# Taps and the next head's preparation dealt anew over the levels, and the decays' mask and beta moved into the exponent

## What was changed

Three things are altered together. The next head's preparation and the taps are dealt anew over the half levels: `sumsq_k`, `decay`, `decay_win` and `kk` stand half a level earlier, the taps of k at levels 1a, 1c and 2a in place of 2a, 2c and 3a, and those of v and q from 3c on; VectorE forms the coupling matrix at chain step 6a (behind level 5a), ahead of that step's tap. The fills of the third head are dealt anew with the same sum, 88. And the mask and beta go into the exponent: a product of the identity with a mask of 0 and -30000 opens the sum of the decays in each bank, and ln(beta) is the bias of the exponential, which now takes one instruction a block of 128 columns, for the bias differs from block to block. GpSimd's masked beta and its multiplication of `gam` are gone.

```diff
@@ -41,6 +41,7 @@
 RING = 5
+MASKED = 30000.0
 PIECES = 4
@@ -70,7 +71,7 @@
 CHAIN_STEPS = ["chain0"] + [f"chain{c}{ac}" for c in range(1, 8) for ac in "ac"]
-PREP_AT = {"level3c": "sumsq_k", "level4a": "decay", "level4c": "decay_win", "level5a": "kk", "level6a": "sumsq_q"}
+PREP_AT = {"level3a": "sumsq_k", "level3c": "decay", "level4a": "decay_win", "level4c": "kk", "level6a": "sumsq_q"}
 PREP = tuple(PREP_AT.values())
@@ -78,15 +79,16 @@
     (10, 10, 10, 10, 10, 8, 10, 8, 8, 6, 4, 4, 6),
-    (10, 10, 10, 8, 8, 4, 8, 6, 8, 6, 2, 4, 4),
+    (10, 10, 10, 10, 10, 6, 8, 6, 6, 4, 2, 3, 3),
     (6, 6, 6, 6, 4, 4, 0, 0, 0, 0, 0, 0, 0),
...
-TAPS = {"level2a": "kk", "level2c": "k", "level3a": "k", "level4a": "vv", "level4c": "qq", "level5a": "vvqq"}
-SILU_K_AT, SILU_QV_AT = "level3a", "level5a"
+TAPS = {"level1a": "kk", "level1c": "k", "level2a": "k", "level3c": "v", "level4a": "vqq", "level4c": "vqq", "level5a": "v"}
+SILU_K_AT, SILU_QV_AT = "level2a", "level5a"
+COUPLING_AT = CHAIN_STEPS[11]
 STEPS = []
@@ -186,7 +188,7 @@
         fin_lhs = sb("fin_lhs", [P, HALF])
-        beta_m = sb("beta_m", [P, SEQ])
+        shifts = sb("shifts", [P, (LEVELS + 1) * P])
         gam = sb("gam", [P, SEQ])
@@ -236,10 +238,12 @@
         m_tri = sb("m_tri", [P, 2, CH], BF16)
-        m_strict = sb("m_strict", [P, 2, P], BF16)
+        m_strict = sb("m_strict", [P, 2, P], F32R)
+        ident_r = sb("ident_r", [P, P], F32R)
+        lnb = sb("lnb", [P, HEADS, TT])
         m_ge = sb("m_ge", [P, P], BF16)
         col_i, row_i, xor_i = (start[:, n * P:(n + 1) * P].bitcast(I32) for n in range(3))
-        shift_i = beta_m[:, 0:(LEVELS + 1) * P].bitcast(I32).rearrange("p (l n) -> p l n", n=P)
+        shift_i = shifts[:, :].bitcast(I32).rearrange("p (l n) -> p l n", n=P)
         wba = t1[:, 0:KT * 8].rearrange("p (k n) -> p k n", k=KT)
@@ -297,8 +301,8 @@
             sumsq_mm lnk lnq rk_done rq_done kn_done qn_done right_done decay_mm decay_win_mm gam_exp gwin_exp
-            gamb_done gti_done kk_mm l_done b0_done x0_done v_T_mm vb_done k_T_mm kd_done
-            qk_mm aqk_done qg_done x0T_mm y0_evac s_mm t1_evac xt_mm rhs_done lhs_done own_set own_done tri_done fin_dve fin_mm fin_act beta_tabs beta_m_done y_mm y_upd
+            beta_floor gti_done kk_mm l_done b0_done x0_done v_T_mm vb_done k_T_mm kd_done
+            qk_mm aqk_done qg_done x0T_mm y0_evac s_mm t1_evac xt_mm rhs_done lhs_done own_set own_done tri_done fin_dve fin_mm fin_act beta_tabs lnb_done y_mm y_upd
             m_mm m_evac_act m_evac_dve ks_mm right_made s_upd_mm s_upd o_mm o_evac
@@ -530,24 +534,8 @@
-            def masked_beta(h):
-
-                pool_.wait_ge(S["sc_dve"], 6)
-                pool_.wait_ge(S["consts_done"], 4)
-                if h:
-                    pool_.wait_ge(S["gamb_done"], h)
-                for odd in range(2):
-                    pool_.tensor_tensor(b3(beta_m[:, halfc(odd)]), bc(even_odd(beta[:, h, :])[:, odd, :], P),
-                                        bm(m_strict[:, odd, :], TT // 2), ALU.mult).then_inc(S["beta_m_done"], 1)
-
             def decays(h):
-                pool_.wait_ge(S["gam_exp"], 2 * (h + 1))
-                pool_.wait_ge(S["beta_m_done"], 2 * (h + 1))
-                for n in range(PIECES):
-                    c = piece(n)
-                    last = pool_.tensor_tensor(gam[:, c], gam[:, c], beta_m[:, c], ALU.mult)
-                last.then_inc(S["gamb_done"], 1)
                 pool_.wait_ge(S["gwin_exp"], h + 1)
@@ -567,7 +555,6 @@
             make_slab_lo(3)
-            masked_beta(0)
             right_sides(0)
@@ -609,7 +596,6 @@
                             right_sides(h + 1)
-                            masked_beta(h + 1)
                         elif step == "decay_win":
@@ -689,6 +675,8 @@
             act.activation(sc[:, 3, :, :], sc[:, 4, :, :], ACT.Ln).then_inc(S["sc_act"], 1)
+            act.wait_ge(S["beta_floor"], 1)
+            act.activation(lnb[:, :, :], lnb[:, :, :], ACT.Ln).then_inc(S["lnb_done"], 1)
@@ -731,8 +719,12 @@
                         act.wait_ge(S["kn_done"], h + 1)
+                    act.wait_ge(S["lnb_done"], 1)
                     for half in range(2):
-                        act.activation(gam[:, halfc(half)], bank(PREP_BANKS[half]), ACT.Exp).then_inc(S["gam_exp"], 1)
+                        for b in range(TT // 2):
+                            last = act.activation(gam[:, halfc(half)][:, blk(b)], bank(PREP_BANKS[half])[:, blk(b)], ACT.Exp,
+                                                  bias=lnb[:, h, 2 * b + half:2 * b + half + 1])
+                        last.then_inc(S["gam_exp"], 1)
                 elif step == "decay_win":
@@ -919,6 +911,9 @@
             dve.tensor_tensor(m_strict[:, 1, :], row_i[:, :], col_i[:, :], ALU.is_lt).then_inc(S["consts_done"], 1)
+            dve.wait_ge(S["consts_done"], 4)
+            dve.tensor_scalar(m_strict[:, :, :], m_strict[:, :, :].bitcast(F32), -1.0, MASKED, ALU.add, ALU.mult)\
+               .then_inc(S["consts_done"], 1)
             dve.tensor_tensor(m_ge[:, :], row_i[:, :], col_i[:, :], ALU.is_ge).then_inc(S["cmp_done"], 1)
@@ -954,7 +949,7 @@
                        .then_inc(S["consts_done"], 1)
-                dve.wait_ge(S["consts_done"], 4 + PG)
+                dve.wait_ge(S["consts_done"], 6 + PG)
                 dve.tensor_tensor(pool_bias[:, :], cols[:, COL_POOL_B:COL_POOL_B + PG],
@@ -967,6 +962,7 @@
             dve.wait_ge(S["ident_done"], 2)
+            dve.tensor_copy(ident_r[:, :], ident[:, :]).then_inc(S["consts_done"], 1)
             for k in range(KT):
@@ -1047,6 +1043,7 @@
             dve.wait_ge(S["sc_dve"], 7)
+            dve.tensor_scalar(lnb[:, :, :], beta[:, :, :], 1e-37, None, ALU.max).then_inc(S["beta_floor"], 1)
             dve.tensor_tensor(sc[:, 5, :, :], sc[:, 2, :, :], sc[:, 5, :, :], ALU.subtract).then_inc(S["sc_dve"], 1)
@@ -1086,7 +1083,7 @@
                 elif step == "kk":
-                    dve.wait_ge(S["gamb_done"], h + 1)
+                    dve.wait_ge(S["gam_exp"], 2 * (h + 1))
                     lmat = lmats[h % 2]
@@ -1241,10 +1238,13 @@
                             chain(h - 1, step)
-                        if h + 1 < HEADS:
-                            conv_taps(dve, h + 1, due, taken)
-                        due = ""
-                    elif step in PREP and h + 1 < HEADS:
+                        if step == COUPLING_AT and h + 1 < HEADS:
+                            prep(h + 1, "kk")
+                        if step != "chain0":
+                            if h + 1 < HEADS:
+                                conv_taps(dve, h + 1, due, taken)
+                            due = ""
+                    elif step in PREP and step != "kk" and h + 1 < HEADS:
                         prep(h + 1, step)
@@ -1477,6 +1477,7 @@
                     pe.wait_ge(S["mask_done"], 1)
+                    pe.wait_ge(S["consts_done"], 6)
                     if h:
@@ -1485,7 +1486,8 @@
                         o, m = bank(PREP_BANKS[half]), (tri, suf)[half]
-                        pe.matmul(o, m[:, :], right_hi[:, halfc(half)], start=True, stop=False)
+                        pe.matmul(o, ident_r[:, :], bm(m_strict[:, half, :], TT // 2), start=True, stop=False)
+                        pe.matmul(o, m[:, :], right_hi[:, halfc(half)], start=False, stop=False)
                         last = pe.matmul(o, m[:, :], right_lo[:, halfc(half)], start=False, stop=True)
```

## What the kernel has to compute

```python
G = jnp.cumsum(g, axis=-1)
diff = G[..., :, None] - G[..., None, :]
gamma = jnp.exp(jnp.where(incl, diff, -jnp.inf))
kk = jnp.einsum('bhnid,bhnjd->bhnij', k, k)
a_mat = jnp.where(strict, kk * beta[..., :, None] * gamma, 0.0) + jnp.eye(CHUNK, dtype=q.dtype)
...
sol = lax.linalg.triangular_solve(a_mat, rhs, left_side=True, lower=True, unit_diagonal=True)
```

## Baseline

| | before |
|---|---|
| time, median of 3 runs | 425.27 us (422.95 to 426.78) |
| profiled execution, its own time | 426.0 us |
| span of its slowest core (core 0) | 424.3 us; the other cores 415.2 to 421.7 us |
| mean granted TensorE clock | 0.923 on core 0, 0.932 to 0.947 on the others |
| TensorE busy | 379.4 us, 89% of the span |
| VectorE busy | 240.5 us, 57% |
| ScalarE busy | 173.9 us, 41% |
| GpSimd busy | 149.2 us, 35% |
| chain that ended last | TensorE 65%, VectorE 13%, issue 7%, DMA 7%, ScalarE 5%, GpSimd 2% |

### One profiled run, no edit

How to read it: one execution, slowest core, us unless ns; L and a number is a source line. 1 busy time by engine, 2 the same in 40 slices (tenths; PEclk the granted TensorE clock), 3 DMA queues, 4 the chain that set the end, 5 groups by cost and what they waited for, 6 DMA issues and landing times.

```text
span 424.3 us, 7393 instructions; the slowest of 8 cores (415.2 to 424.3 us)
## 1 busy us (share of the span) xinstructions
PE 379.4 (89%) x2922; PEld 324.1 (76%) x2922; DVE 240.5 (57%) x509; ACT 173.9 (41%) x301; POOL 149.2 (35%) x157
## 2 busy tenths in 40 slices
PE   0799997989699998998978798989999999999994
PEld 0557865867577676876878687989999999999993
DVE  5997997575856669466864546424433333323333
ACT  2873365155440545306433043215443444344444
POOL 9323356731709026420310420002444333444340
PEclk9999999899999999899979989999888888888988
DMA  7931100005500021000499802500897777878001
GB/s 201 312 127 52 50 2 21 30 0 163 235 2 2 2 99 51 2 2 0 141 305 323 322 3 67 185 0 2 297 287 267 253 271 273 282 283 294 26 0 50
DMA packets 13170, 56.02 MB, mean 132 GB/s; under 512 B 1744, under 2 KB 3024, under 8 KB 10064
## 3 DMA queue, kind: packets, MB, share of 16 engines
q1 hardware_dynamic: 12848, 55.40, 37.9%
q10 hardware_dynamic: 288, 0.16, 0.3%
HBM read 55.03 MB, written 0.52 MB: 131 GB/s over the span
## 4 chain that ended last, share of the span: by engine, by line
PE 65%; DVE 13%; issue 7%; DMA 7%; ACT 5%; POOL 2%; SPq 0%; DVEq 0%; ACTq 0%; POOLq 0%
PE ps L1751 22%; PE ps L1451 14%; DMA stage<-in_w_in 4%; PE ps L1567 3%; PE ps L1729 3%; DMA big<-in_xT 3%; PE ps L1731 3%; PE ps L1733 3%; DVE rstd_row L965 2%; DVE kv L398 2%; PE ps L1525 2%; PE ps L1377 2%; PE ps L1409 2%; PE ps L1537 1%; PE ps L1468 1%
## 5 line engine op out<-in xcount | busy, mean ns | idle before, releaser
L1751 PEld LDWEIGHTS ps<-kv,ring 128*128 128x128 f32 x704 | 95.3, 216 | 1.7
L1751 PE MATMUL ps<-kv,ring 128*128 128x130 f32 x704 | 95.4, 302 | 0.0
L624 POOL TENSOR_TENSOR slab_lo<-ring,slab_hi 128x1024 fp32r<-128x1024 f32 x22 | 51.9, 2358 | 107.0 <-ACT slab_hi L871 107.0
L1290 DVE SCALAR_TENSOR_TENSOR raw<-ps,cols,raw 128x128 f32<-128x128 f32 x88 | 30.9, 351 | 71.2 <-ACT raw L881 69.7
L1451 PE MATMUL ps<-xw_hi,slab_hi 128*128 128x512 f32 (+1 forms) x120 | 49.3, 411 | 0.0
L1451 PE MATMUL ps<-xw_hi,slab_lo 128*128 128x512 f32 (+1 forms) x120 | 48.0, 400 | 0.0
L1451 PE MATMUL ps<-xw_lo,slab_hi 128*128 128x512 f32 (+1 forms) x120 | 47.7, 398 | 0.0
L881 ACT ACTIVATE raw<-ps,cols 128x128 f32<-128x128 f32 x44 | 20.1, 457 | 52.1 <-PE ps L1751 52.1
L513 POOL TENSOR_TENSOR slab_lo<-stage,slab_hi 128x256 fp32r<-128x256 f32 x24 | 18.4, 797 | 57.9 <-ACT slab_hi L640 57.9
L785 ACT ACTIVATE t<-ps 128x256 f32<-128x256 f32 x24 | 9.2, 384 | 59.4 <-PE ps L1377 59.1
L1451 PE MATMUL ps<-xwn,stage 128*128 128x146 f32 x176 | 28.2, 310 | 5.3 <-DMA stage<-in_w_in 5.3
(11 more groups left out here) (307 smaller groups left out, 707.7 us busy)
## 6 DMA issues: line engine op xcount, KB each, us to landing
ring<-in_w_up SPq DMA_DIRECT2D x22, 1024.0 KB, 7.2
ring<-in_w_down SPq DMA_DIRECT2D x22, 512.0 KB, 8.1
stage<-in_w_in SPq DMA_DIRECT2D x20, 512.0 KB, 5.6
big<-in_xT SPq DMA_DIRECT2D x8, 512.0 KB, 12.7
big<-in_w_out SPq DMA_DIRECT2D x1, 2560.0 KB, 13.1
big<-in_w_out SPq DMA_DIRECT2D x1, 1024.0 KB, 5.3
xwn<-in_xT SPq DMA_DIRECT2D x1, 520.0 KB, 3.7
big<-in_w_out SPq DMA_DIRECT2D x1, 512.0 KB, 3.9
```

The lines of the kernel that those rows point to most:

```text
L624: pool_.tensor_tensor(down_lo[:, g % 2, :], ring_down(g), down_hi[:, g % 2, :].bitcast(F32), ALU.subtract)\
L1290: dve.scalar_tensor_tensor(y, bank(up_bank(g, e))[:, LEAD - tap:WIN - tap], cols[:, c + LEAD - tap:c + LEAD - tap + 1], y, ALU.mult, ALU.add)\
L1751: last = pe.matmul(bank(up_bank(g, e))[:, 0:WIN], ring_up(g)[:, e, k, :], h2[:, k, :], start=(k == 0), stop=(k == KT - 1))
```

## Measured

Run time went down by 3.1%.

The changed kernel takes 412.4 us (median of 4 runs) against 424.8 us for the kernel before: the ratio is 0.9692, with a 95% interval of 0.9642 to 0.9742. Some executions are slower because the cores of one die show a lower granted clock (432.2 us, one of the four here); the medians in this document include them, the ratios are of the other runs alone. The gain is 12.4 us where 6.5 us were forecast (418.8 us, from the 425.3 us known then).

What follows compares the result with a forecast made beforehand. TensorE was taken to bound the kernel where the change acts. Gains 5.0 + 1.5 + 2 + 1 - 2 = 7.5 us, less about 1 us for new waits, gave 418.8 us, range 412 to 425.5 us.

Steps and rivals of the forecast that it cites:

- the list of what could be won: TensorE's waits: 5.0 us behind the copy into the inverse, 1.8 us behind the keys' square, 5.3 us behind input weights.
- I expect the 5.0 us to go: TensorE's wait behind the copy into the inverse (L1216): all 5.0 us go, with the multiplication out and preparation asked for earlier.
- The forecast's own example, the second head: GpSimd multiplies decays by masked beta for 4.80 us, VectorE's coupling matrix and the copy follow, TensorE waits 1.83 us.
- The wait for the square of the keys: TensorE's wait behind the square of the next head's keys: about 1.5 us of the 1.8 us go.
- The lower clock: TensorE behind such waits: granted clock 0.83 over 9 us behind the longest, some 1.5 us lost; 2 us for both.
- Two identity products a head: Added on TensorE: two products of 512 columns a head, about 0.5 us a head, 2 us in all.
- 1 us of the 5.3 us for the weights: Third head's dense work dealt earlier, so the prefetch behind the last split slab starts about half a level earlier: 1 us.
- 1 us for new waits: Taken off the sum: taps now stand in levels 1 and 2, where VectorE also evacuates keys and values; about 1 us.
- The counter-case of the forecast: Earlier taps hold up levels 1 and 2, longer exponentials hold kk: 3 to 4 us waits in three heads; 430 us.

## Looking back

### Why the forecast had the direction right and half the size

Main cause. The change makes the kernel 12.4 us faster (424.8 to 412.4 us, ratio 0.969), and most of that comes from the new places: with these alone, GpSimd's masked beta and multiplication kept, the ratio is 0.974; with the mask and beta in the exponent alone it is 0.992. In the kernel before, TensorE waited in each of the first two heads for a copy into the inverse that stood on VectorE behind the next head's coupling matrix. With the changed order VectorE forms that matrix ahead of its last tap, decays and keys' products are asked for half a level earlier, and the wait falls from 5.0 to 0.3 us. The clock of TensorE, which fell to its lower level behind the longer of these waits on all eight cores, stays at 1.00 in the first two heads of that measurement.

The step that failed is the list of what could be won. The forecast read TensorE's waits from 100 us on and put all that lies ahead of it at nothing. Ahead of 100 us the change gained 1.9 us of start-up, 1.0 us of waiting for the square of the keys, and a fall of the clock at the first head's start, at 73.8 to 77.3 us on the slowest core, that had cost about 1.7 us (3.5 us at a clock of 0.52 instead of 1.00, an estimate). That is 4.6 of the 5.9 us by which the gain was larger than forecast.

Point by point, as the forecast's sum had it:

- "The change takes the multiplication out [...] I expect the 5.0 us to go": the size is right (5.0 to 0.3 us), the reason half of it. With the multiplication alone out, 2.6 us stay, for four taps of 4.4 us in all stand ahead of the coupling on VectorE. With the multiplication kept and the places new, only 0.8 us stay, for it ends 4.4 us before VectorE asks. Each of two things held the copy, and the later of the two set the wait. The forecast's own example, the second head, was misread: there VectorE was busy with its taps until the multiplication ended and did not wait for it, and in the first head it waited 1.33 us of TensorE's 3.2 us.
- The wait for the square of the keys, 1.8 us of which 1.5 should go: the kernel before has 2.8 us of it in its whole trace, all gone. The list from 100 us on left out the first, 1.0 us, which ended at 94 us.
- The lower clock, counted at 2 us for both waits: for these two waits the size is about right. Behind the 3.2 us wait the clock fell on all eight cores, which cost 1.7 us on six and 3.4 us on two (estimates from how long it stayed at half); behind the 1.8 us wait it fell on one core of eight. What the term lacked is the fall at the first head's start. In the stretch from the first head's transposes to the second's TensorE's busy time on the slowest core fell from 42.6 to 40.0 us while it took on 0.5 us of products, so the clock gave back about 3.1 us there. Before, the stretch lasted 49.9 to 50.0 us on the three cores with a mean clock of 0.90, 48.7 to 49.2 us on the three with 0.93 and 47.1 to 47.5 us on the two with 0.96, which had no fall at the head's start; now it lasts 42.2 us on all eight, at 1.00. On the slowest core the parts fit: waits of 3.2 and 1.0 us, two falls of 1.7 us, less 0.5 us of products, are 7.1 us, and the stretch got 7.0 us shorter. Why the fall at the start went is shown only in part: in eight profiles of the kernels it came on 25 of the 38 cores on which TensorE waited (0.5 to 1.2 us) before the first head's transposes, and on 5 of the 26 on which it did not, as none of the eight did after the change. The changed kernel has it on two of eight cores of the third chip, where the stretch lasts 44.6 and 45.2 us.
- The start-up, not in the sum at all: 1.9 us. GpSimd's masked beta stretched VectorE's instructions on the way to the keys' sum (one from 0.12 to 0.76 us, a tap from 1.27 to 1.91 us). With a masked beta kept on GpSimd and the rest changed, the start-up goes back from 35.2-35.8 to 37.3 us.
- Two identity products a head, 2 us in all: right as far as seen. They start 0.23 us apart from their neighbours, which makes 1.8 us for eight, and head 2 takes 50.04 us with the whole change against 49.80 us with the places alone: there the exponent costs more than it brings.
- 1 us of the 5.3 us for the weights: the wait is 5.3 us still. The third and fourth heads gained 1.6 us together, where head 1 gained 7.0 and head 2 2.5 us. They are held by the order of transfers: with the MLP's first weights fetched later the slab waits go (5.5 to 0.2 us), and 7.6 us of waiting for the output projection's weights come in their place.
- 1 us for new waits: 0.3 us (the wait for the transposed keys went from 0.6 to 0.9 us). The counter-case of the forecast, a new wait of 3 to 4 us in each of three heads, did not come about; with the keys' taps alone moved, the same wait is 2.6 us, so the place was named rightly. On the chip where that was measured the whole change has 1.9 us of it, so how much there is differs from chip to chip or core to core; that was not taken apart.

The medians of the stretches add up to 1.9 + 7.0 + 2.5 + 1.6 = 13.0 us; the median span of the eight cores fell by 11.3 us (417.4 to 406.1 us), for medians of single stretches need not add up to that of the whole. What is not settled: how the 2.6% of the places divide between the coupling ahead of the taps, the half level of the preparation and the third head's fills. With the keys' taps early alone the kernel gains 0.5%, so most is in these three together, if the parts add.

### What to carry to other kernels

When an in-order engine is named as the last releaser, list everything that it does between its last free moment and the awaited instruction, and what each of these waits for; here taking out one of two holders took away half of the wait. Look also whether the engine sat idle at all before the awaited instruction. Moving the request earlier often removes a wait without making the slow work any shorter, and it can be tried by itself. Price a wait of TensorE with the clock behind it, by comparing cores at different granted clocks on the same stretch. And list the waits and the clock from the first instruction on, not only where the change seems to act.

### What the runs showed of the hardware

A wait of 3.2 us was followed by the lower clock, on all eight cores; one of 1.8 us in the next head was so on one core of eight. TensorE's timeline of the kernel before, in head 1:

```profile
111.06 0.40 PE L1451 MATMUL ps<-xw_lo,slab_hi 128*128 128x512 f32 x1
111.30 0.40 PE L1451 MATMUL ps<-xw_hi,slab_hi 128*128 128x512 f32 x1
114.91 0.66 PE L1367 MATMUL ps<-ident,inv 128*128 128x128 f32 x2 [3.21 <-DVE inv L1216]
...
117.16 0.63 PE L1451 MATMUL ps<-xw_lo,slab_hi 128*128 128x512 f32 x1
117.59 0.63 PE L1451 MATMUL ps<-xw_hi,slab_hi 128*128 128x512 f32 x1
```

A product of 512 columns starts 0.24 us after its neighbour ahead of the wait, and 0.43 us after it behind: the levels of 2.4 and 1.2 GHz. The Trainium skill, page "TensorE: Matmul & The Clock Gate", Part 1, has 215.7 ns start to start for products of 512 columns on a warm array and 426.7 ns on a cold one; the trace agrees on the second and is a little above the first.

GpSimd's elementwise work costs VectorE time even where nothing waits for its result: a small VectorE instruction went from 0.12 to 0.80 us and one from 0.18 to 1.04 us beside it. The Trainium skill, page "GPSIMD Engine Reference", Key points, says that the two share SBUF interfaces, with contention for VectorE instructions with two SBUF inputs or in a 2-port mode; the stretched TENSOR_TENSOR, with two inputs in SBUF, fits that, and the evacuation from PSUM behind it kept its 0.30 us. Whether the stretched TENSOR_SCALAR, with one input, ran in such a mode no trace here shows.

The MLP ran at two speeds on different chips. Its products of 512 columns in the kernel before, on the first chip:

```profile
347.02 0.43 PE L1729 MATMUL ps<-slab_hi,rwin_hi 128*128 128x512 f32 x1
347.29 0.43 PE L1731 MATMUL ps<-slab_hi,rwin_lo 128*128 128x512 f32 x1
```

and those of the changed kernel on the third, 0.23 us apart instead of 0.27:

```profile
337.05 0.39 PE L1731 MATMUL ps<-slab_hi,rwin_hi 128*128 128x512 f32 x1
337.28 0.40 PE L1733 MATMUL ps<-slab_hi,rwin_lo 128*128 128x512 f32 x1
```

The granted clock of that stretch was 0.83 to 0.89 on the first chip's cores and 0.99 to 1.00 on those of the second and third, and it took 127.2 to 132.5 us (kernel before) and 116 us. No run here shows why.

ScalarE's eight exponentials of 128 columns took 2.18 us, against 1.09 us for two of 512 columns: 0.27 us each, against 0.55.
